# Own-token products of layer 1: four fp32r products per block replaced by two fp32 products in the array's two column halves

### What is the reference?

```
h  = rms_norm(x, g_mix);  z = h @ w_in        # GLU input, retention q/k/v/gate, MLA down-projections, 3 gates
y_a = conv module(z) @ w_conv_out             # depthwise conv of width 31, layer norm, swish
y_b = retention(z)   @ w_ret_out
y_c = attention(z, c_q @ w_uq, ...) @ w_mla_out
x = x + (sigmoid(gA)*y_a + sigmoid(gB)*y_b + sigmoid(gC)*y_c) @ w_out
hf = rms_norm(x, g_ffn);  x = x + (silu(hf @ w_gate) * (hf @ w_up)) @ w_down
x = x + sigmoid(rms_norm(x, g_ple) @ w_ple_gate) * (p @ w_ple_proj)
```

### What was edited?

Every own-token block except the three of `uq` becomes kind W, and such a block is now two fp32 products that write different halves of the bank: K tile k into rows 0 to 32, K tile k + 1 into rows 64 to 96. The sum of the two row groups by DVE stays as it was, now as a sum of two K halves. ACT's high parts, POOL's and DVE's low parts of these blocks go, as do the halves of all activations but `c_q`; PE now waits for the full activations (`st_full`, for `p` its load) where it waited for the low halves.

```diff
-KINDS = {0: ("PPP",), 1: ("P",), 2: ("PP",), 4: ("PWPP",), FT // 2: ("PDPDPDPDPDP",)}
-OF_STAGE = {"rg": ("PDPP", "PWPP"), "gate_b": ("PWPP", "PPPP"), "ret_out": ("PWWP", "PWPP"), "gate_c": ("PDPP",), "ffn_in": ("PWWP",),
-            "ple_gate": ("PDPP", "PWPP")}
 KIND = ["P"] * B0[LAST]["q_a"]
 for _name, _b, _c in NARROW[3:]:
-    _k = OF_STAGE.get(_name, KINDS[PER[_name]])
-    for _g in range(1 if _name == "uq" else _c):
-        KIND += _k[_g % len(_k)]
-DVE_LOWS = [n for n in range(NBLK) if KIND[n] == "D"]
+    KIND += ("P" if _name == "uq" else "W") * _b
...
                 def there(name):
-                    pe.wait_ge(st_low.s, ST[name] + 1)
+                    if name == "p":
+                        pe.wait_ge(p_loaded.s, p_loaded.at(l, DMA))
+                    elif name == "c_q":
+                        pe.wait_ge(st_low.s, 1)
+                    else:
+                        pe.wait_ge(st_full.s, FULL[name])
...
                 def block_products(out, n, k, st, rows, first, last):
-                    if n in SPLIT_NO:
-                        low_there(n)
-                    else:
-                        pe.wait_ge(w_loaded[n % RAW].s, (n // RAW + 1) * DMA)
-                    for s in range(2):
-                        cols = slice(s * G, s * G + G)
-                        if n in SPLIT_NO:
-                            w = (w_hi[SPLIT_NO[n] % HIGH][:, cols], w_lo[n % RAW][:, cols])
-                            a, ins = halves_product(out, w, st, k + s, rows, first and s == 0, last and s == 1)
-                        else:
-                            a = ins = mm(out[0:rows, :], st.whole(k + s, rows), w_raw[n % RAW][:, cols], start=False, stop=False)
-                        if s == 0:
-                            a.then_inc(w_begun.s, 1)
-                    return ins
+                    pe.wait_ge(w_loaded[n % RAW].s, (n // RAW + 1) * DMA)
+                    w = w_raw[n % RAW]
+                    mm(out[0:rows, :], st.whole(k, rows), w[:, 0:G], start=first, stop=last).then_inc(w_begun.s, 1)
+                    return mm(out[64:64 + rows, :], st.whole(k + 1, rows), w[:, G:2 * G], start=first, stop=last)
...
# ScalarE: high() is kept for "c_q" alone; gone are high("h"), ("ret"), ("conv"), the copy of p, ("mla"), ("mix"), ("h_ffn"), (a0 to a10), ("h_ple")
# VectorE: lows_at() and its calls go; low() is kept for "c_q" alone; gone are the same names as above
```

More of the change, by code:

```diff
@@ L980, in narrow_layer, with __init__ @@
                 class Operand:
-                    def __init__(self, halves, full, tile=0):
-                        self.halves, self.full, self.tile = halves, full, tile
+                    def __init__(self, full, tile=0):
+                        self.full, self.tile = full, tile
                     def whole(self, k, rows):
                         return self.full[:, self.tile + k, 0:rows]
-                    def both(self, k, rows):
-                        return self.halves[:, self.tile + k, 0:64 + rows]
@@ L992, in high @@
-                    def high(self, k, rows):
-                        return self.halves[:, self.tile + k, 0:rows]
-                h_own = Operand(h_halves, h_full)
-                def there(name):
-                    pe.wait_ge(st_low.s, ST[name] + 1)
+                h_own = Operand(h_full)
+                def there(name):
+                    if name == "p":
[4 more added lines that the diff above has]
+                        pe.wait_ge(st_full.s, FULL[name])
@@ L1001, in operand, with halves_product @@
                 def operand(name):
-                    return Operand(a_halves, a_full, TILE[name]) if name != "p" else Operand(p_halves, p_full)
-                def halves_product(out, w, st, k, rows, first, last):
+                    return Operand(a_full, TILE[name]) if name != "p" else Operand(p_full)
+                def halves_product(out, w, k, first, last):
+                    tile = TILE["c_q"] + k
+                    both, high = a_halves[:, tile, 0:64 + R], a_halves[:, tile, 0:R]
@@ L1006, in halves_product @@
                     if last:
[L1007 to L1010, removed]
+                        a = mm(out[0:R, :], high, w[1], start=False, stop=False)
@@ L1012, in block_products @@
+                        return a, mm(out[0:64 + R, :], both, w[0], start=False, stop=True)
+                    a = mm(out[0:64 + R, :], both, w[0], start=first, stop=False)
+                    return a, mm(out[0:R, :], high, w[1], start=False, stop=False)
                 def block_products(out, n, k, st, rows, first, last):
[L1014 to L1017 removed]
@@ L1831, in narrow_layer @@
                 sample_copy(l)
-                high("mla")
                 cut_at(B["ple_proj"] + 1)
-                high("mix")
                 cut_at(B["ffn_in"])
@@ L1842, in narrow_layer @@
                     narrow_sig("ffn_in", j, en[0:R, j % 4, :], cols=slice(0, 256))
-                    if j >= 2:
-                        high(f"a{j - 2}")
-                cut_at(B["ffn_out"])
-                high(f"a{FT // 2 - 2}")
-                cut_at(B["ffn_out"] + 1)
-                high(f"a{FT // 2 - 1}")
                 cut_at(B["ple_gate"])
@@ L2393, in narrow_layer @@
                     tt(qk[:, HR + m, :], qk[:, HR + m, :], et[:, m, :], ALU.add).then_inc(rope_ready.s, 1)
-                for z in (a_halves, p_halves):
-                    v.memset(z[:, :, R:64].bitcast(F32), 0.0).then_inc(dve_step.s, steps.one())
+                v.memset(a_halves[:, :, R:64].bitcast(F32), 0.0).then_inc(dve_step.s, steps.one())
                 for m in range(8):
@@ L2618, in narrow_layer @@
                 v.tensor_copy(full_of("mla")[:, :, OWN:R], bank[4][:, 0:8].rearrange("p (q b) -> p q b", q=4)[:, :, 0:1]).then_inc(st_full.s, 1)
-                low("mla")
                 settled()
```

62 lines of the change are left out of this document (7 added, 55 removed).

### What did one profiled run look like?

One profiled execution on the slowest core, in us unless ns is written; L12 is line 12 of the kernel. 1 busy time (PEld: TensorE's weight loads), 2 busy tenths in 40 slices (PEclk: granted clock), 3 DMA queues, 4 the chain that ended last, 5 costly groups with the idle time before them and its releaser, 6 DMA issues.

```text
span 1243.2 us, 16222 instructions; the slowest of 8 cores (1232.0 to 1243.2 us)
## 1 busy us (share of the span) xinstructions
PE 1004.6 (81%) x6269; PEld 814.6 (66%) x6269; DVE 747.2 (60%) x1040; ACT 603.0 (49%) x1120; POOL 694.4 (56%) x287
## 2 busy tenths in 40 slices
PE   3967765899878799898898998788887798679865
PEld 3966754789855689898888998675444493322232
DVE  4798699354464454477777014944885665636674
ACT  3622335356455555544554547335567345335554
POOL 3764335049610026757777977357884516747576
PEclk9978897899977899899999999799788788789977
DMA  8743330255410014564444574337784406479873
GB/s 288 229 142 102 104 101 18 68 161 182 151 44 1 1 52 162 160 212 158 158 155 160 172 225 153 102 120 244 230 234 136 135 1 204 150 244 323 297 239 121
DMA packets 55957, 190.64 MB, mean 153 GB/s; under 512 B 8390, under 2 KB 11782, under 8 KB 55240
## 3 DMA queue, kind: packets, MB, share of 16 engines
q1 hardware_dynamic: 52808, 183.00, 46.2%
q0 software_dynamic: 288, 4.72, 1.2%
q10 hardware_dynamic: 2784, 1.89, 0.5%
HBM read 186.51 MB, written 3.07 MB: 152 GB/s over the span
## 4 chain that ended last, share of the span: by engine, by line
PE 35%; DVE 23%; ACT 11%; issue 5%; DMA 4%; POOL 2%; ACTq 0%; DVEq 0%
PE bank L601 7%; PE bank L602 7%; PE bank L603 7%; DVE zt L2197 4%; DMA w_raw<-in_stream 4%; ACT w_hi L1307 4%; DVE zt L2194 3%; PE bank L1024 2%; PE bank L1009 2%; POOL w_lo L589 2%; PE bank L1010 2%; DVE x_sel L2376 1%; ACT et L1315 1%; PE bank L958 1%; DVE zl L2323 1%
## 5 line engine op out<-in xcount | busy, mean ns | idle before, releaser
L589 POOL TENSOR_TENSOR w_lo<-w_raw,w_hi 128x1024 fp32r<-128x1024 f32 x281 | 692.2, 2485 | 528.7 <-ACT w_hi L1307 528.3
L1307 ACT ACTIVATE w_hi<-w_raw 128x1024 fp32r<-128x1024 f32 x295 | 306.6, 1051 | 218.0 <-DMA w_raw<-in_stream 110.9
L601 PE MATMUL bank<-h_hi,w_hi 128*128 128x258 f32 x1032 | 307.6, 298 | 69.0 <-DVE zt L1909 24.7
L602 PE MATMUL bank<-h_lo,w_hi 128*128 128x258 f32 x1032 | 300.4, 291 | 0.0
L603 PE MATMUL bank<-h_hi,w_lo 128*128 128x258 f32 x1032 | 299.3, 290 | 0.0
L601 PEld LDWEIGHTS bank<-h_hi,w_hi 128*128 128x128 f32 x1032 | 203.9, 198 | 77.4 <-issue 37.2
L602 PEld LDWEIGHTS bank<-h_lo,w_hi 128*128 128x128 f32 x1032 | 205.1, 199 | 0.2
L603 PEld LDWEIGHTS bank<-h_hi,w_lo 128*128 128x128 f32 x1032 | 204.7, 198 | 0.0
L1925 DVE SCALAR_TENSOR_TENSOR yconv<-u_ext,vecs,yconv 128x256 f32<-128x256 f32 x124 | 107.1, 913 | 0.6
L1909 DVE TENSOR_TENSOR zt<-bank,rstd 128x258 f32<-128x258 f32 x108 | 42.7, 417 | 62.6 <-PE bank L603 57.4
L1009 PE MATMUL bank<-w_hi,h_halves 128*97 128x512 f32 (+1 forms) x113 | 54.3, 481 | 16.7 <-DVE h_halves L2348 10.0
(11 more groups left out here) (441 smaller groups left out, 1916.5 us busy)
## 6 DMA issues: line engine op xcount, KB each, us to landing
w_raw<-in_stream SPq DMA_DIRECT2D x331, 512.0 KB, 4.4
tab<-in_tab SPq DMA_DIRECT2D x1, 1734.0 KB, 23.1
xT<-in_x SPq DMA_DIRECT2D x1, 1032.0 KB, 5.2
uk<-in_uk SPq DMA_DIRECT2D x2, 512.0 KB, 7.5
uv<-in_uv SPq DMA_DIRECT2D x2, 512.0 KB, 9.2
out_ret_p<-ret_stage ACTq DMA_DIRECT2D x2, 512.0 KB, 6.8
uk_t<-in_ukt SPq DMA_DIRECT2D x2, 512.0 KB, 7.3
out_ckv_o<-ckvT ACTq DMA_DIRECT2D x2, 258.0 KB, 4.2
```

The costliest lines, as they stand in the source:

```text
L589: pool.tensor_tensor(w_lo[n % RAW][:, :], w_raw[n % RAW][:, :], w_hi[SPLIT_NO[n] % HIGH][:, :].bitcast(F32), ALU.subtract)\
L601: a = mm(out, w[0], rhs[0], start=first, stop=False)
L602: mm(out, w[0], rhs[1], start=False, stop=False)
L1307: return A(out, in_, ACT.Copy, **kw)
```

### How long did it take before?

| what | value |
|---|---|
| time, median of 3 runs | 1260.18 us (1257.92 to 1262.57) |
| span of the profiled execution, slowest core (core 5) | 1243.2 us |
| spans of all cores | 1232.0 to 1243.2 us |
| PE busy in the span | 1004.6 us (81%) |
| DVE, ACT, POOL busy | 747.2, 603.0, 694.4 us |
| DMA, mean over the span | 153 GB/s |

### What happened to the run time?

Each kernel ran four times on the first chip:

| | median us | runs |
|---|---|---|
| before | 1260.31 | 1257.92 to 1262.57 |
| changed | 1191.38 | 1188.76 to 1191.64 |

A forecast was written before the change was run, and what follows sets the result against it. No one engine bounds the 395 us at stake; the feed-forward becomes bound by loads. Savings by stretch, 13 + 7 + 5 + 6.5 + 7 + 9 + 19 + 2 = 68.5, give 1260.2 - 68.5 = 1192 us, range 1168 to 1228.

The forecast's parts named there:

- The halves overlap: PE's W blocks: the two column halves run together, 0.89 us a block, against 1.78 with no overlap.
- rival B: On PE, the halves run one after the other at 2.4 GHz, 1.78 us a block; 1262 us, no change; chance 0.06.
- The loads bound the feed-forward: 1099.2 to 1218.1: PE's 0.89 us a block is below the load's 1.64, so loads set 99.8 us, saving 19.
- about seven loaded when it begins: Feed-forward start: about seven of 66 blocks already loaded, leaving 59 x 1.64 + 3 = 99.8 us.
- GpSimd holds up DVE: DVE's chain: an add from two SBUF operands takes 2.74 us while GpSimd works, 0.68 where it is idle.
- ScalarE's halves and their waits: ScalarE's program: 111 high halves at 1.05 us and 83.0 us of load waits delay activations; exponentials wait 1.7 us.
- The first stretch: 848.2 to 920.1, 32 own blocks and `uq`: DVE's in-order chain sets the end; 13 us saved of 71.9.
- Walked 16, taken 13: 848.2 to 920.1: following each engine's order gave 16 us saved; 13 was taken, allowing for PE at 1.2 GHz.
- rival A: Halves overlap but PE stays at 1.2 GHz, 1.78 us a block; 1211 us; chance 0.12.
- The ends: 1218.1 to 1243.2: chain to first product 7.6 becomes 3.5 us, last load 13 to 14 us in; saved 2.
- The median stands 17.0 above the span: Whole kernel: the runs' median is 17.0 us above the 1243.2 us span, so the forecast starts from 1260.2.
- The full walk gives 82: Own part: following every engine's order with removed work gone and DVE steps short saves 82 us; sets the range's low end.

The follow-up runs named there:

- one_half: Changed kernel with the two K tiles of a block multiplied one after the other, except in each group's first block; 1240.46 us, ratio 0.9808.
- before_look: The kernel before, unchanged, profiled once more on another chip; 1266.5 us beside a slowest span of 1264.7.
- after_again: The changed kernel, unchanged, run again on the chip of the runs of the change in parts; 1199.64 us, ratio 0.9465.
- `uq` run: Changed kernel with the three `uq` blocks multiplied in fp32 and the halves of `c_q` removed; 1198.28 us, ratio 0.9376.

### Why was the prediction right, and where it was not?

The sum against core 5, from the starts of the first products (before, changed; saved):

| stretch of before | before | changed | saved | forecast |
|---|---|---|---|---|
| 848.2 to 920.1 | 71.9 | 67.5 | 4.4 | 13 |
| 920.1 to 960.8 | 40.7 | 29.9 | 10.8 | 7 |
| to 974.1 | 13.4 | 14.0 | -0.6 | 0 |
| to 999.7 | 25.6 | 20.8 | 4.8 | 5 |
| sample keys | 28.7 | 28.1 | 0.6 | 0 |
| 1028.4 to 1060.9 | 32.5 | 24.9 | 7.6 | 6.5 |
| 1060.9 to 1078.3 | 17.3 | 9.6 | 7.7 | 7 |
| 1078.3 to 1099.2 | 20.9 | 10.4 | 10.5 | 9 |
| 1099.2 to 1218.1 | 118.9 | 104.4 | 14.5 | 19 |
| 1218.1 to 1243.2 | 25.1 | 19.6 | 5.5 | 2 |
| sum | 395.0 | 329.1 | 65.9 | 68.5 |

- **The halves overlap: right.** 0.86 us a block for the 0.89 taken. The picture was off in one thing: the records of the two halves start together, where the prediction had the last record of one half run with the first of the other. The price is the same. With the overlap gone (one_half) the ratio is 0.9808, which is 1236 us on the first chip and not 1262: rival B's price was too high by 26 us (its first stretch, 77 for 71.9, is also a loss of 5 and not of 6). It most likely gave the work taken from the other engines too little, which no run tests by itself.
- **The loads bound the feed-forward: right, its start wrong.** The rate was 327 GB/s, 1.60 us a block for 1.64, and half the load gave a stretch of 68.8 us. But "about seven loaded when it begins" failed: in the rows above two blocks lie ready at 1064.20, and the third makes PE wait. The stages before it had become short as well, and from 1019.3 on the DMA share is 0.75 to 0.94 instead of about 0.6. 64 x 1.60 + 2 = 104.4 instead of 59 x 1.64 + 3 = 99.8. The 4.5 us are not lost to another engine: the time taken from the stages ahead was loading time. The ring with 13 buffers, filled in the sample keys, gives it back. The Trainium skill (HBM Reference, "Specifications (TRN2)") puts a core's share at about 358 GB/s. With all cores of this chip loading, each moved 327 to 333 between 1070 and 1150 us; worked out from the page's figure, a block would take an estimated 1.46 us, which no run here reached.
- **GpSimd holds up DVE: right, and priced too low in one place.** The earlier trace rows showed it for the gating; its idle work brings back 34 to 38 us of the own part, `mla_out`'s 6 of the 7 forecast. In 920.1 to 960.8 the forecast put most of its 7 us on ScalarE; GpSimd's idle work alone brings back all of the stretch. It also hits steps that the prediction didn't list: the 96 x 258 ropes (481 to 1197 ns) and scales and copies with one SBUF operand. The Trainium skill (SBUF — State Buffer, "SBUF: two separate sides") names the latter too, as DVE's two-port mode; by that rule such a step waits for a whole GpSimd instruction, and the 2.38 us of a step of 0.22 beside subtractions of 2.45 agree.
- **ScalarE's halves and their waits: right.** 17 to 20 us with the idle copies, 3.8 of it around the exponentials, as the earlier trace rows let expect, and nothing from `mla_out` on.
- **The first stretch: the step that failed.** "Walked 16, taken 13" became 4.4 on core 5 (by the medians of the cores 9.3 against the first profile and 13.4 against before_look, for the first profile of the changed kernel; 4.9 and 9.0 for after_again). DVE's busy time did shrink by 17.8 us, from 53.8 to 36.0, so it no longer set the end. Two things stood in its place. The first is the one that the prediction named and did not price: ScalarE's wait for the three `uq` blocks, 15.6 us, with 8.05 us of PE behind it. On the eight cores the first product of `uq` begins 30.2 to 32.5 us after the first own-token product, where it began at 29.6 to 31.6 in the kernel before, so up to there the change saved nothing. With `uq` in fp32 it begins 20.5 to 25.3 us in. The second goes with the clock, behind `uq`: the rest of the stretch, 42.5 us in the kernel before (40.3 on core 5), took 30.1 to 31.7 us on the five cores whose clock in the stretch was 0.89 to 0.92, and 36.3 to 36.9 on the three, core 5 among them, with 0.81 or 0.82. Without the `uq` wait the stretch is still 61.8 us.
- **The clock: rival A fell, but not everywhere.** The feed-forward ran at 0.98 with PE busy 73.0 of 104.4 us; there the forecast said 0.7 to 0.9. The blocks of `rg` at 897.22 ran at 1.2 GHz, behind the 8 us in which PE waited and the small products after it, and the query's 14.0 us had 0.51. The kernel before had 0.50 (886.6 to 890.5) and 0.54 in the same two places, so the change did not bring this about.
- **The ends.** `ple_gate` saved 5.5 for 2. The chain to the first product is 3.4 us (1168.60 to 1171.95), as forecast; the last product begins 11.8 us in, at 1180.35, where the forecast had the last load land 13 to 14 us in.
- **"The median stands 17.0 above the span": wrong.** 1.8 us lie outside a span; the other 15 were a shorter execution, 12.5 of them ahead of the own part, where its clock was higher (0.86 against 0.75 in the rows above). It did little harm, as the wide part is the same in both kernels. But the base of the sum was short too: before_look's own part is 399.8 us against 391.7 (its time was 2.9 us above the median beside it), which makes the saving 72 to 75 us by the medians of the cores. The 65.9 of the table is low against that by 6 to 9 us, and 4.1 of the 8.1 us by which before_look's own part is the longer lie in the first stretch (76.6 for 72.5).

- **"The full walk gives 82": a slip in the sum.** The walked savings add up to 78 to 81 us (16 + 9.7 + 5 + 10 + 7 + 9 to 12 + 19 + 2). It moves only the low end of the range.

What stays open: why the granted clock of the same stretch differs between cores and executions (0.73 to 1.00 in the first stretch of the `uq` run, 0.69 to 0.91 in that of after_again, where the cores took 59.4 to 74.1 us); what DVE's own low halves, 25 us of its time, cost by themselves, as no run put them back; and whether a fuller ring alone changes `ffn` in the kernel with split stages around it.

### What carries over to other kernels?

When every block gets cheaper at once, ask which queue was resting in the slow stages: the loads fell behind by five blocks before the feed-forward began, and the buffers that the change had freed were what made it whole. Work of GpSimd between two SBUF buffers has to be priced at DVE, by DVE's steps from and to SBUF, however small they are, and not by GpSimd's idle time. Test parts of a change in both directions, since a seam between old and new stages can cost as much as a part gains.

### What was not expected of the hardware?

- Two fp32 products of 33 columns each into different halves of the output rows started within 0.01 us of each other in 265 of the 296 pairs of core 5, within 0.08 in all, and took the time of one: 0.43 us a step at a granted clock of 1.00 and 0.85 at 1.2 GHz.
- A DVE scale of 96 x 8 fp32 numbers, 0.22 us alone, took 2.38 us beside GpSimd's subtraction, while a DVE reduction of 128 x 512 (686 ns in both runs) and steps that read PSUM kept their times.
- Two executions of one kernel, on two chips, had granted clocks of 0.86 and 0.75 in the same 200 us and spans 21 us apart.
